# Score matmuls of two attention units in one slot of every two, in a hybrid attention, gating and MLP block on eight cores

## The edit

`qk` and `exp` of two units are issued in every even slot, those of the slots two and three ahead, and none in the odd slots. `bias` of the same two units is issued in the even slot too, the second one after the slot's other work and ahead of its `accumulate`. The start issues two units ahead in place of three. The instructions and their waits are the same.

```diff
@@ pe_program
-        for u in range(3):
+        for u in range(2):
             qk(0, 0, u)
         for n, (P, k) in enumerate(SLOTS):
-            if n + 3 < len(SLOTS):
-                P1, k1 = SLOTS[n + 3]
-                qk(P1, k1 // 8, k1 % 8)
+            if n % 2 == 0:
+                for P1, k1 in SLOTS[n + 2:n + 4]:
+                    qk(P1, k1 // 8, k1 % 8)
             for it in slot_fill(P, k):
                 fill(it)
             pv(P, k // 8, k % 8)
@@ act_program
-        for u in range(3):
+        for u in range(2):
             exp(0, 0, u)
         for n, (P, k) in enumerate(SLOTS):
-            if n + 3 < len(SLOTS):
-                P1, k1 = SLOTS[n + 3]
-                exp(P1, k1 // 8, k1 % 8)
+            if n % 2 == 0:
+                for P1, k1 in SLOTS[n + 2:n + 4]:
+                    exp(P1, k1 // 8, k1 % 8)
             items = slot_fill(P, k)
             for it in items:
                 evac_fill(it)
@@ dve_program
         for n, (P, k) in enumerate(SLOTS):
-            if n + 2 < len(SLOTS):
-                P1, k1 = SLOTS[n + 2]
+            ahead = SLOTS[n + 2:n + 4] if n % 2 == 0 else []
+            for P1, k1 in ahead[:1]:
                 bias(P1, k1 // 8, k1 % 8)
             items = slot_fill(P, k)
             for it in items:
@@
             if (P, k) in SCALE_AT:
                 scale_attn(P - 1, SCALE_AT[(P, k)] // 2, SCALE_AT[(P, k)] % 2)
+            for P1, k1 in ahead[1:]:
+                bias(P1, k1 // 8, k1 % 8)
             accumulate(P, k // 8, k % 8)
```

## The program it belongs to

```python
DILATED_PATTERNS = ((128, 1), (512, 4), (2048, 16))
...
    scores = jnp.einsum('brhnqd,brhnkd->brhnqk', qs, kb)
    ...
    p = jnp.exp(scores - m)
    l = jnp.sum(p, axis=-1, keepdims=True)
    o = jnp.einsum('brhnqk,brhnkd->brhnqd', p, vb) / l
    lse = (m + jnp.log(l))[..., 0]
...
    w = jax.nn.softmax(jnp.stack(lses, axis=0), axis=0)
    return jnp.sum(w[..., None] * jnp.stack(outs, axis=0), axis=0)
```

## Where the time went without the edit

| | us |
|---|---|
| median of the timed runs | 1938.76 |
| lowest of the timed runs | 1937.59 |
| span of the profiled execution, slowest core | 1940.7 |
| spans of the eight cores in it | 1919.0 to 1940.7 |
| PE matmuls busy | 1790.7 (92%) |
| ACT busy | 917.8 (47%) |
| DVE busy | 911.3 (47%) |
| chain that ended last, share of PE | 82% |

### Profiler output for the unedited kernel

One profiled execution on the slowest core, in us unless ns is written; L12 is line 12 of the kernel. 1 busy time (PEld: TensorE's weight loads), 2 busy tenths in 40 slices (PEclk: granted clock), 3 DMA queues, 4 the chain that ended last, 5 costly groups with the idle time before them and its releaser, 6 DMA issues.

```text
span 1940.7 us, 35156 instructions; the slowest of 8 cores (1919.0 to 1940.7 us)
## 1 busy us (share of the span) xinstructions
PE 1790.7 (92%) x12096; PEld 932.8 (48%) x12096; DVE 911.3 (47%) x1262; ACT 917.8 (47%) x1569; POOL 426.3 (22%) x355
## 2 busy tenths in 40 slices
PE   3777797999999998987899999999999999999997
PEld 2333444556666665654444444444444444444443
DVE  4677744678888887888421402214123032140102
ACT  4665435678888898876421312313123032132221
POOL 0212330000000001010331433414234233142330
PEclk9989998999999999998999999999999999999998
DMA  8565326677554554121635464266453644555433
GB/s 211 152 155 152 109 53 130 114 134 134 113 113 91 135 118 123 43 69 52 223 113 191 180 217 163 89 215 228 142 185 130 228 153 141 184 207 176 136 126 116
DMA packets 72779, 278.72 MB, mean 144 GB/s; under 512 B 7840, under 2 KB 20512, under 8 KB 62752
## 3 DMA queue, kind: packets, MB, share of 16 engines
q1 hardware_dynamic: 67104, 241.30, 36.9%
q0 software_dynamic: 5504, 35.16, 12.2%
HBM read 273.85 MB, written 54.53 MB: 169 GB/s over the span
## 4 chain that ended last, share of the span: by engine, by line
PE 82%; DMA 7%; DVE 4%; issue 3%; ACT 3%; DVEq 0%; ACTq 0%; SPq 0%; POOL 0%; POOLq 0%
PE ps L989 23%; PE ps L906 22%; PE ps L859 12%; PE ps L956 6%; PE ps L886 6%; PE ps L932 5%; PE ps L869 3%; PE ps L815 3%; DMA xt<-x_own 2%; DMA wqkv<-w_qkv 2%; PE ps L800 1%; DMA vT<-kvh 1%; DVE xs L1260 1%; PE ps L892 1%; ACT junkx L1042 1%
## 5 line engine op out<-in xcount | busy, mean ns | idle before, releaser
L989 PE MATMUL ps<-W2b,aT 128*128 128x512 bf16 x2048 | 443.3, 379 | 0.0
L906 PE MATMUL ps<-hn2T,W1b 128*128 128x512 bf16 x1984 | 441.1, 380 | 0.8 <-ACT rl L1175 0.8
L703 POOL TENSOR_TENSOR aT<-rl 128x512 bf16<-128x512 f32 x256 | 274.4, 1082 | 524.0 <-ACT rl L1175 524.0
L989 PEld LDWEIGHTS ps<-W2b,aT 128*128 128x128 bf16 x2048 | 200.4, 98 | 241.6
L906 PEld LDWEIGHTS ps<-hn2T,W1b 128*128 128x128 bf16 x1984 | 193.6, 98 | 233.0 <-issue 3.4
L1127 ACT ACTIVATE P<-ps 128x1024 bf16<-128x1024 f32 x288 | 287.6, 1021 | 36.4 <-PE ps L932 34.7
L859 PE MATMUL ps<-hnT,wqkv 128*128 128x512 bf16 x1152 | 278.1, 386 | 9.9 <-DMA wqkv<-w_qkv 8.6
L1438 DVE TENSOR_TENSOR h<-h,ps 128x512 f32<-128x512 f32 x64 | 44.0, 687 | 507.6 <-PE ps L989 507.6
L1175 ACT ACTIVATE rl<-ps 128x512 f32<-128x512 f32 x256 | 151.2, 597 | 276.3 <-PE ps L906 239.3
L1181 ACT ACTIVATE junkc<-h 128x512 bf16<-128x512 f32 x64 | 40.4, 631 | 403.1 <-DVE h L1438 396.1
L1397 DVE TENSOR_TENSOR P<-P,wt 128x1024 bf16<-128x1024 bf16 x288 | 211.6, 735 | 8.3 <-ACT P L1127 7.9
(11 more groups left out here) (95 smaller groups left out, 1495.2 us busy)
## 6 DMA issues: line engine op xcount, KB each, us to landing
W2b<-w2s SPq DMA_DIRECT2D x128, 512.0 KB, 7.6
W1b<-w1s SPq DMA_DIRECT2D x62, 1024.0 KB, 8.8
xt<-x_own SPq DMA_DIRECT2D x32, 512.0 KB, 7.7
h<-x_res SPq DMA_DIRECT2D x32, 512.0 KB, 7.5
out<-ot SPq DMA_DIRECT2D x32, 512.0 KB, 6.3
wqkv<-w_qkv POOLq DMA_DIRECT2D x12, 768.0 KB, 10.3
xt<-x_halo SPq DMA_DIRECT2D x16, 512.0 KB, 6.2
w1s<-w_ff POOLq DMA_DIRECT2D x8, 1024.0 KB, 12.2
```

Source lines behind the costliest of these rows:

```text
L703: gp.tensor_tensor(out=aT[:, f, :], in0=rl[n % 2][:], in1=rl[n % 2][:], op=ALU.mult).then_inc(aT_done, 1)
L906: m = pe.matmul(ps[:, bk, :], lhsT=W1b[w1_buf(n)][:, c, cc * 128:(cc + 1) * 128], rhs=hn2T[T % 2][:, c, :], start=c == 0, stop=c == 7)
L989: m = pe.matmul(ps[:, blk, :], lhsT=aT[:, f, blk * 128:(blk + 1) * 128], rhs=W2b[n % NW2][:, cc, :], start=g == 0 and cc == 0, stop=g == 7 ...
```

## Expected

TensorE's own sequence was taken to bound the steady attention stage. 144 gaps of 0.10 us gave 14.4 us, taken as 15 to 16 us, less about 2 us where TensorE is not the limit: 1925 us, range 1911 to 1938.

## Measured

New time over old: 0.9906, so faster.

The kernel after takes 1922.04 us in the median against 1938.76 us before. The ratio of the two is 0.9906, with a 95% interval of 0.989 to 0.9922: faster by 0.9%.

The account below looks back on a forecast made before the run.

Parts of the forecast that it names:

- What bounds the stage: Steady attention stage: TensorE sets the pace, busy 60.00 of 60 us, against ScalarE's 53.45 and VectorE's 49.52.
- the price of a score group: TensorE, weight load after 64-row score matmuls: about 0.10 us lost each time, 0.16 us as upper bound.
- where it counts: Attention stage: 144 of 288 gaps go, 14.4 us; about 2 us left out where TensorE is not the limit.
- The step with the wrong sign: ScalarE: Paired exponentials ahead of emptying the projection's bank: burstiness, little to show; ScalarE's share from 89% to about 91%.
- The way to the other side: ScalarE falls behind and stops TensorE half a microsecond in every third pair: 24 us lost, about 1948 us.

## Afterwards

### Why the prediction was right in its time and off in its terms

**The main cause.** The kernel became faster by 0.9% (1938.76 to 1922.04 us) because TensorE goes from 128-row to 64-row matmuls and back once in two slots of the attention stage instead of twice, and because ScalarE does the two exponentials of a pair back to back, so that a pair of score groups seldom comes apart (one of twelve in a pass, and three of twelve without it). With every score matmul made to contract over 128 rows, the old and the new order gave the same pass of 24 slots, 46.6 us each, where with 64 rows they gave 46.8 and 44.7 us. With two units' scores issued together, but exponentials and biases as before, the kernel took 1941.29 us, ratio 1.0000. With all of the change but ScalarE's order it took 1938.77 us, ratio 0.9987, and with all but VectorE's order 1925.15 us, ratio 0.9932, as good as the change within the intervals. With ScalarE's and VectorE's order but single score groups it took 1944.51 us, ratio 1.0028.

**What bounds the stage.** That TensorE sets the pace in the steady part held: its sequence became shorter there, and the passes with it.

**The step that failed first: the price of a score group.** The prediction counted only the end of a group of score matmuls and put 0.10 us on each pair of slots, with 0.16 us as the upper bound. There is as much at the beginning: one group of 6 score matmuls took 0.33 us alone, two together 0.56 us. A pair of slots on TensorE went from 0.33 + 0.33 + 0.55 us (two score groups and the value or transpose group behind the second) to 0.56 + 0.45 us, 0.20 us less. The undisturbed passes (24 slots each) shortened by 2.1 us, which is 0.18 us for each of their 12 pairs, above the upper bound that was given. Busy times over passes 5 to 8 close the sum, first of the kernel before (core 3), then of the changed kernel (core 0); the columns are the stretch, its length, and the busy us and instructions of PE, PEld, DVE, ACT and POOL, then the granted clock and the DMA share and GB/s:

```profile
510.10:697.10 187.00, 187.00 (x1943) 118.49 (x1941) 155.58 (x249) 167.16 (x226) 12.14 (x22) 1.00 0.53 114
...
498.80:677.40 178.60, 176.86 (x1942) 117.97 (x1941) 155.10 (x249) 165.92 (x226) 12.17 (x23) 1.00 0.57 120
```

The same matmuls kept TensorE busy for 10.1 us less, 0.21 us for each of 48 pairs. The 1.7 us in which it stood idle after the change are four waits of scores for exponentials, one in a pass, and take the 0.21 us down to the 0.18. The trace before hinted at the price of the beginning: 1024 columns of scores took 0.33 us with two heads at once in the array, where the same columns of the value matmuls, over all 128 rows, took 0.44 us. Half of that, 0.22 us, would have been an estimate for the scores without such a price, and the second group's 0.23 us bears it out.

The Trainium skill, page "TensorEngine Tiling (Array Packing)", section "Key Properties", says that changing the tiling mode, not just the tile, drains TensorE. The traces agree in so far as either change costs time: 0.10 us at each end of a 64-row group, and nothing of it once all groups have 128 rows (0.44 and 0.88 us for one and two groups). That a drain fills this time is not shown by them.

**The step that failed second: where it counts.** The attention stage has 12 passes of 24 slots; their lengths were measured between exponentials, as means over the eight cores. The prediction spread the gain over all 144 pairs of slots and took off 2 us for stretches that TensorE doesn't limit. The three passes 9, 10 and 12 gained 0.6 + 0.3 - 0.7 = 0.2 us instead of three times 2.1. The seven passes 1, 4 to 8 and 11 gained 14.9 us, and passes 2 and 3, in which TensorE waits for weights in part, 3.0 us together; in sum 18.1 us. The price was too low by half and the number of pairs that gain too high, and the two errors partly cancelled: 13 to 14 us were forecast, of which about 1 us was put on top of 144 times 0.10 us without a reason, and 18 us came. That the time came out within 3 us of the forecast is in part luck.

What holds the late passes was read from the traces and not tried. As means over the eight cores, scores waited 5.7 us for exponentials in pass 9 (4.5 before), value matmuls 6.5 us for VectorE in pass 10 (3.9 before), and the transposes of the MLP's input (L892) 11.7 us for VectorE's normalised rows (L1381) in pass 12 (9.6 before). In pass 9 ScalarE also scales eight blocks of the output weights, 1.15 us each, and waits for their loads. The chain of waits of the changed kernel there:

```profile
708.57 3.40 DMA wof<-w_out
...
712.05 1.16 ACT wo L1146
...
713.27 4.88 DMA wof<-w_out
```

In pass 10 one square on GpSimd lasts 7.03 us and one VectorE multiplication beside it 7.25 us instead of 0.69, and TensorE stands for 6.05 us, where it stood for 3.83 us before; the 2.2 us more are what an undisturbed pass gains. The timeline of the changed kernel:

```profile
731.10 7.03 POOL L696 TENSOR_TENSOR sq<-mixT 128x4096 bf16<-128x4096 bf16 x1
...
731.43 7.25 DVE L1432 TENSOR_TENSOR att<-acc,rec 64x512 bf16<-64x512 f32 x1 [0.22 <-ACT rec L1139]
...
739.42 1.01 PE L956 MATMUL ps<-P,vaug 128*128 128x128 bf16 x8 [6.05 <-DVE acc L1425]
```

**The step with the wrong sign: ScalarE.** The prediction called two exponentials in a row a burden that would show little. They did cost something, the 0.4 us of waits in a pass, but they are what lets the pairs pay: with one at a time and a denominator between them, three pairs of score groups in a pass come apart, scores wait 1.4 us a pass for the exponentials that free their banks of PSUM, an undisturbed pass costs 46.2 us instead of 44.7, and the last pass takes 4 us more; for the last pass the cause is not shown. ScalarE's share in the steady part rose as far as was said and a little further, from 142.48 us of work between 480 and 640 us to 148.49 us (both on core 0).

**The way to the other side** (ScalarE stops TensorE in every third pair, about 1948 us) did not come about with the change, where one pair in twelve loses 0.4 us. It did in part with ScalarE's order put back, where three in twelve lose 0.1 to 0.9 us each; at 1938.77 us almost all of the gain was lost.

### What to carry to other kernels

Where matmuls over 64 rows alternate with matmuls over 128, count both ends of each run of 64-row matmuls, 0.10 us each here, and join the runs; here a single group of six matmuls over 64 rows (0.33 us and 0.10 behind it) was worth no more than the same group over 128 rows (0.44 us). When a producer's work is put in pairs, the consumer that frees its buffers has to take them in pairs too, or some pairs come apart at the second buffer, as here three of twelve did. And count a gain per unit only over the units whose pace that engine sets.

### What the runs showed of the hardware

- Score matmuls over 64 rows, one head in each half of the array's rows, ran in about half the time of 128-row ones when they came behind another such group: the second group of 1024 columns added 0.23 us, against 0.44 us over 128 rows. The two ends of a single group took that back: the kernel before with 128-row scores had a pass of 46.6 us, against 46.8 us with 64 rows.
- A VectorE multiplication of two SBUF operands that usually takes 0.69 us that began beside a GpSimd square of 7.03 us ended about 0.56 us behind it, on all eight cores: in pass 10 it took 7.25 to 7.55 us after the change, and another one 6.95 us before. The one meeting cost TensorE 3.83 us before and 6.05 to 7.03 us after. An addition of an SBUF and a PSUM operand that VectorE ran inside the same square before the change kept to 0.67 us. The Trainium skill, page "GPSIMD Engine Reference", section "Specifications", says that GpSimd shares its SBUF interfaces with VectorE, with contention for VectorE instructions of two SBUF inputs; the trace agrees, with these 6.95 to 7.55 us.
